# An encoder layer on eight cores: the first four output projection units run between the band's last four steps, and the norm gains are spread by TensorE

## The chip, the cores and the metric

The kernel runs on eight cores of one Trainium2 chip. Each core owns 64 of the 512 tokens and computes the whole layer for them; the weights are read by every core from the chip's memory. The time is that of one execution on the device, in microseconds (us) of the slowest core; lower is better. TensorE multiplies matrices, VectorE and ScalarE work on rows, GpSimd does a few small operations, SyncE issues nearly all transfers.

## The reference, cut to what matters

```python
u = rmsnorm(h, attn_norm_g)                      # x: 512 x 2048, float32
proj = u @ w_in                                  # q, k, v of head groups A and B (8 q heads, 2 k/v heads each)
oa = global_axial_attention(qa, ka, va, q_norm_g, k_norm_g, tabs)   # q, k normalised per head, rotated; all 512 keys
ob = window_sink_attention(qb, kb, vb, rel_bias_table, sink_logits) # 384 keys, + bias, a sink logit per head
h = h + concat(oa, ob) @ w_out
m = rmsnorm(h, mlp_norm_g)
h = h + square(relu(m @ w_up)) @ w_down          # hidden 8192
e = rmsnorm(p @ ple_w, ple_norm_g)
h = h + sigmoid(rmsnorm(h, gate_norm_g) @ w_gate) * e
return rmsnorm(h, final_norm_g)
```

## The kernel before

All weights are laid out as 186 units of 128 x 2048 float32, 1 MB each, in the order in which TensorE uses them, and stream through 20 slots in SBUF. `allocate` (line 71) gives each unit the slot that was last used earliest; twelve slots (NEAR) are free from the start, six (LATE) lie where x's transposes were and come free with units 20 to 23, two (LAST) come free after the attention. SyncE's program is one list: `load(u)` (line 285) waits until the unit that held the slot before has been used (`BEFORE[u]`), then issues one transfer of 1 MB. As the list is in order, a unit that waits for its slot holds up all transfers behind it. Small constants are put into the list behind certain units.

TensorE works through the units in this order:
- Units 0 to 19, four groups of five: one unit for keys and values of group A (`kv_unit`), then four for q (`q_unit`). The keys and values of all 512 tokens are needed by each core, in full precision: every 128-row step `keys_values(s)` (line 436) is made of three products, of the high parts of x and weight and of the cross terms, whose halves ScalarE (`x_hi`, `w_hi`) and VectorE (`x_lo`, `w_lo`) split off. There are 16 such steps, k = 0 to 15, each preceded by transposes of a block of x. Behind the last one stands `norm_sum(N_X, 1)`, the sum of squares of the core's own tokens out of `h`, from which VectorE and GpSimd make `rstd` for q.
- Units 20 to 23 (`U_KVB`): 16 steps for keys and values of group B, the band's steps, with the whole attention A between them: `transpose_ka` behind step 1, `transpose_q` behind 3, `scores` behind 4, the transposes of the probabilities behind 6 and 8, `apply_probs` behind 9 and 11. What a step used is handed back by `kv_step`; a unit is used when its fourth step is done.
- Units 24 to 39 (`U_OUT`): the output projection, one unit per 128 rows. Units 24 to 27 need the heads of the first pair only. The attention in the band stands between the first eight: `transpose_kb` behind 0, `scores` behind 1, transposes behind 4 and 5, `apply_probs` behind 6 and 7.
- then four chunks of up and down projection (the per-layer embedding's two units after the first), and 16 units of the gate.

`unit` (line 417) is four products of 64 x 512 columns; the two halves of the 2048 columns are folded onto 128 partitions. `transpose_q` turns q by a product with `turn`, which puts the second group's tokens in reverse order, as the bias rows are read skewed. On GpSimd the order is: six operations for the rotation tables with the norm gains (lines 370 to 380, they need `cos`, `sin` and `qk_gain`), two copies of the sink, the sum of bias and `valid` (line 391), `x_rstd`, `rstd` of the own tokens, `k_rstd` (404), `q_rstd` (406). VectorE's list waits for the own tokens' folded sum (line 860), then scales the keys (`ka_tok`, 866), rotates and normalises them, splits the halves of the band's steps in between, and does the same for q up to `q_tok` (919).

The gains of the per-layer embedding's norm and of the last norm are loaded as `gate` and `final_gain`, each row repeated on 64 partitions, behind the first unit that needs a slot freed after the attention (unit 50).

## Time and profile before

| | us |
|---|---|
| median of 3 runs | 642.89 (642.67 to 646.98) |
| the profiled execution | 643.08 |
| its span on the slowest core (core 2) | 641.3 |
| spans of the eight cores | 629.7 to 641.3 |
| busy in the span: TensorE / VectorE / ScalarE / GpSimd | 487.0 / 96.4 / 86.9 / 17.4 |
| moved by DMA | 203.55 MB, 317 GB/s over the span |

The span runs from a core's first instruction to its last; the time of the execution has 1.8 us around it. All times of rows below are us from the start of the span on core 2. PE is TensorE, DVE is VectorE, ACT is ScalarE, POOL is GpSimd, SPq is SyncE's queue of transfers. "L421" is line 421 of the kernel. In a timeline, neighbouring instructions of one line are put together: "x16" is their number, and one matrix product of float32 can show as two passes.

### The profile page before, as it was taken

What the parts mean: (1) busy time and instruction counts of PE and PEld (TensorE: products, weight loads), DVE (VectorE), ACT (ScalarE), POOL (GpSimd) and SP (SyncE); (2) the same over time, 40 slices, a digit from 0 to 9 for tenths busy, and PEclk for the clock granted to TensorE, in tenths of its full rate; (3) what the DMA queues carried; (4) which work ended last, traced back from release to release, by engine and by line L of the source; (5) the groups of instructions that cost most, each with busy time, mean ns of one, the idle gap of its engine ahead of it and who ended that gap; (6) DMA issues with size and microseconds to landing.
All of it is one profiled execution on the core that took longest, in us unless ns stands there. A gap on an engine that the chain in (4) does not pass through costs nothing.

```text
span 641.3 us, 4911 instructions; the slowest of 8 cores (629.7 to 641.3 us)
## 1 busy us (share of the span) xinstructions
PE 487.0 (76%) x2018; PEld 197.2 (31%) x2018; DVE 96.4 (15%) x176; ACT 86.9 (14%) x208; POOL 17.4 (3%) x23
## 2 busy tenths in 40 slices
PE   8999979799999999866667666666666667666763
PEld 4464555588343333211112111112111112112111
DVE  4242256663401000000000000000000000001002
ACT  3241335472310002000000000001000001001002
POOL 0000222100000000000000000000000000000001
PEclk9998898889888889899999999999999999999897
DMA  7999999974899999999999999999999999999981
GB/s 171 344 331 288 268 358 343 340 272 190 250 331 323 342 339 349 346 348 332 338 346 345 344 346 326 345 342 347 346 336 333 344 347 349 346 323 343 343 300 39
DMA packets 35126, 203.55 MB, mean 317 GB/s; under 512 B 4144, under 2 KB 8304, under 8 KB 11552
## 3 DMA queue, kind: packets, MB, share of 16 engines
q1 hardware_dynamic: 34944, 202.98, 93.8%
q8 instruction: 16, 0.26, 0.2%
q10 hardware_dynamic: 160, 0.26, 0.1%
q14 instruction: 6, 0.05, 0.0%
HBM read 202.68 MB, written 0.54 MB: 317 GB/s over the span
## 4 chain that ended last, share of the span: by engine, by line
DMA 58%; PE 21%; DVE 1%; ACT 1%; issue 0%; POOL 0%; SPq 0%; POOLq 0%; DVEq 0%; ACTq 0%
DMA raw<-in_weights 37%; PE bank L421 13%; DMA raw_late<-in_weights 11%; DMA raw_last<-in_weights 10%; PE bank L443 1%; PE bank L446 1%; PE bank L449 1%; PE bank L542 1%; PE bank L523 1%; PE bank L531 1%; PE bank L500 0%; SPq L289 0%; PE bank L533 0%; ACT junk L692 0%; POOL q_rstd L406 0%
## 5 line engine op out<-in xcount | busy, mean ns | idle before, releaser
L421 PE MATMUL bank<-raw,act_b 128*64 128x512 f32 x416 | 105.0, 632 | 36.6 <-DMA raw<-in_weights 35.7
L421 PE MATMUL bank<-raw,act_a 128*64 128x512 f32 x368 | 91.0, 623 | 36.9 <-DMA raw<-in_weights 36.6
L421 PE MATMUL bank<-raw_late,act_a 128*64 128x512 f32 x200 | 50.6, 630 | 24.7 <-DMA raw_late<-in_weights 24.4
L421 PEld LDWEIGHTS bank<-raw,act_b 128*64 128x64 f32 x416 | 28.0, 141 | 104.5 <-issue 62.2
L421 PE MATMUL bank<-raw_late,act_b 128*64 128x512 f32 x176 | 43.1, 615 | 16.8 <-DMA raw_late<-in_weights 16.8
L421 PEld LDWEIGHTS bank<-raw,act_a 128*64 128x64 f32 x368 | 24.2, 140 | 102.0 <-DMA raw<-in_weights 63.6
L1020 DVE TENSOR_SCALAR y<-bank,rstd 128x512 f32<-128x512 f32 x4 | 3.0, 750 | 289.3 <-PE bank L421 289.3
L792 ACT ACTIVATE y<-bank,rstd 128x512 f32<-128x512 f32 x4 | 2.8, 688 | 313.8 <-PE bank L421 313.8
L443 PE MATMUL bank<-w_hi,x_hi 128*128 128x512 f32 x112 | 35.8, 438 | 5.5 <-ACT w_hi L658 5.5
L421 PE MATMUL bank<-raw,xt 128*64 128x512 f32 x128 | 34.4, 688 | 3.8 <-DMA raw<-in_weights 3.8
L446 PE MATMUL bank<-w_lo,x_hi 128*128 128x512 f32 x112 | 32.7, 410 | 0.8 <-DVE w_lo L834 0.8
L449 PE MATMUL bank<-w_hi,x_lo 128*128 128x512 f32 x112 | 32.4, 407 | 0.0
L421 PEld LDWEIGHTS bank<-raw_late,act_a 128*64 128x64 f32 x200 | 12.8, 140 | 59.9 <-DMA raw_late<-in_weights 42.1
L834 DVE TENSOR_TENSOR w_lo<-raw,w_hi 128x512 fp32r<-128x512 f32 x32 | 21.9, 686 | 35.9 <-ACT w_hi L658 35.9
L421 PEld LDWEIGHTS bank<-raw_late,act_b 128*64 128x64 f32 x176 | 11.5, 139 | 47.4 <-DMA raw_late<-in_weights 30.0
L832 DVE TENSOR_TENSOR x_lo<-xt,x_hi 128x512 fp32r<-128x512 f32 (+1 forms) x32 | 21.9, 684 | 24.1 <-ACT x_hi L652 24.1
L443 PEld LDWEIGHTS bank<-w_hi,x_hi 128*128 128x128 f32 x112 | 20.8, 203 | 13.8 <-issue 8.3
L658 ACT ACTIVATE w_hi<-raw 128x512 fp32r<-128x512 f32 x32 | 19.8, 619 | 36.3 <-DMA raw<-in_weights 36.3
L446 PEld LDWEIGHTS bank<-w_lo,x_hi 128*128 128x128 f32 x112 | 22.5, 202 | 6.1 <-DVE w_lo L834 1.2
L449 PEld LDWEIGHTS bank<-w_hi,x_lo 128*128 128x128 f32 x112 | 22.4, 200 | 4.8
L652 ACT ACTIVATE x_hi<-xt 128x512 fp32r<-128x512 f32 (+1 forms) x32 | 18.4, 573 | 34.3 <-DVE xt L829 29.5
L421 PE MATMUL bank<-raw_last,act_a 128*64 128x512 f32 x64 | 16.0, 627 | 5.9 <-DMA raw_last<-in_weights 5.9
(137 smaller groups left out, 258.5 us busy)
## 6 DMA issues: line engine op xcount, KB each, us to landing
raw<-in_weights SPq DMA_DIRECT2D x122, 1024.0 KB, 32.8
raw_late<-in_weights SPq DMA_DIRECT2D x48, 1024.0 KB, 33.3
raw_last<-in_weights SPq DMA_DIRECT2D x14, 1024.0 KB, 33.2
raw<-in_x SPq DMA_DIRECT2D x3, 1024.0 KB, 15.2
raw<-in_weights SPq DMA_DIRECT2D x8, 256.0 KB, 14.9
raw<-in_x SPq DMA_DIRECT2D x4, 256.0 KB, 5.6
bias<-bias_scratch SPq DMA_DIRECT2D x2, 384.0 KB, 9.2
h<-in_x SPq DMA_DIRECT2D x2, 256.0 KB, 13.4
```

What stands on the lines that cost most here:

```text
L421: last = pe.matmul(bank[rows(b // 2), banks[b % 2], :], act, raw_of(u)[:, cols(b)], start=start, stop=stop)
L443: pe.matmul(bank[:, B_KV + j, :], x_hi[:, s % X_RING, j * P:(j + 1) * P], hi, start=k == 0, stop=False)
L446: pe.matmul(bank[:, B_KV + j, :], x_hi[:, s % X_RING, j * P:(j + 1) * P], lo, start=False, stop=False)
L449: last = pe.matmul(bank[:, B_KV + j, :], x_lo[:, s % X_RING, j * P:(j + 1) * P], hi, start=False, stop=k == KT - 1)
L523: pe.matmul(bank[:, S_BANK[i], 0:w], qt[:, window, 2 * n:2 * n + 2, :], keys[:, n // 2, :], start=True, stop=True).then_inc(scored, 1)
L531: last = pe.matmul(out_, in_, turn[:, 2:4, :], start=True, stop=True)
L542: last = pe.matmul(bank[:, S_BANK[2 * r], 0:2 * P], v[:, m, kv * HD:(kv + 1) * HD], pt[r % 2][:, m, :, :], start=m == 0, stop=m == tiles - 1)
L652: act.activation(x_hi[:, s % X_RING, 0:w], xt[:, k, 0:w], ACT.Copy).then_inc(x_hi_done, 1)
L658: act.activation(w_hi[:, s % W_RING, :], raw_of(u)[:, cols(s % GROUPS)], ACT.Copy).then_inc(w_hi_done, 1)
L832: dve.tensor_tensor(x_lo[:, s % X_RING, 0:w], xt[:, k, 0:w], f(x_hi[:, s % X_RING, 0:w]), ALU.subtract).then_inc(x_lo_done, 1)
L834: dve.tensor_tensor(w_lo[:, SLOT[u], cols(s % GROUPS)], raw_of(u)[:, cols(s % GROUPS)], f(w_hi[:, s % W_RING, :]), ALU.subtract).then_inc( ...
L1020: dve.tensor_scalar(y[:, COLS:FOLD], bank[:, B_UP[1], :], rstd[:, N_MLP:N_MLP + 1], 0.0, ALU.mult, ALU.max).then_inc(y_dve, 1)
```

## The change

Several things change at once:
- `out_unit(0)` to `out_unit(3)` run behind steps 12 to 15 of the band. Behind step 15 come output units 4 and 5 with `transpose_kb` between them, the band's scores, units 6 and 7, then all four transposes and both `apply_probs` in a row, and the rest. `turn_of` makes the slot allocation follow: unit 23's slots are refilled after those of output units 0 to 2.
- x's first block and unit 0 are loaded whole, not in quarters. Four more warm-up products stand ahead of the first step.
- The bias rows are loaded behind unit 23 instead of 9, in four transfers instead of two; sink and `valid` there too; `cos`, `sin` and `qk_gain` behind units 16 to 18 instead of 11 and 12; `h` behind unit 30 instead of 13; p and two gains behind 31 instead of 18.
- The own tokens' norm is taken from `x_ms`, the mean squares of all tokens, by two products behind the second of the last four q units; ScalarE no longer squares `h` for it.
- On GpSimd the sum of bias and `valid` moves behind `q_rstd`; the sink needs no copies, as it is loaded in the layout that is used.
- q is transposed with the identity; the order of tokens and heads is made by the copies out of PSUM, two per half instead of one.
- `gate` and `final_gain` are loaded as two rows each, and a product with a row of ones (`widen`) spreads each over 64 partitions, in the first up chunk; ScalarE copies the result.

```diff
+OUT_EARLY = 4
...
+def turn_of(u):
+
+    return U_OUT + OUT_EARLY - 1.5 if u == U_OUT - 1 else u
...
-        n = min((n for n in last if last[n] < u), key=lambda n: (last[n], n))
+        n = min((n for n in last if last[n] < u), key=lambda n: (turn_of(last[n]), n))
...
-            for k in range(CB):
-                part = slice(k * P, (k + 1) * P)
-                sp.dma_start(raw[:, 0, :].rearrange("p (t c) -> p t c", t=TT)[:, :, part], x_v[:, :, part]).then_inc(first_x_in[k], 16)
-                sp.dma_start(raw_of(0)[:, cols(k)], weights[0, :, cols(k)]).then_inc(first_w_in[k], 16)
-                if k == 1:
-                    load_bias_parts()
+            sp.dma_start(raw[:, 0, :].rearrange("p (t c) -> p t c", t=TT), x_v[:, :, cols(0)]).then_inc(first_x_in[0], 16)
+            sp.dma_start(raw_of(0), weights[0]).then_inc(first_w_in[0], 16)
             load_x(1)
+            load_bias_parts()
...
-                if u == 9:
-                    load_bias()
-                if u == 11:
+                if u == 16:
                     sp.dma_start(cos[:, :, :], c_cos.rearrange("(t p) c -> p t c", p=P)).then_inc(consts_in["rope"], 16)
+                if u == 17:
                     sp.dma_start(sin[:, :, :], c_sin.rearrange("(t p) c -> p t c", p=P)).then_inc(consts_in["rope"], 16)
-                if u == 12:
+                if u == 18:
                     sp.dma_start(qk_gain[:, 0, :], q_norm_g.to_broadcast([P, HD])).then_inc(consts_in["qk_g"], 16)
...
+                if u == U_OUT - 1:
+                    load_bias()
...
-                if u == 13:
+                if u == U_OUT + 6:
                     load_folded(h, x[OWN0:OWN0 + TOK, :], "h")
...
-                    load_folded(gate, ple_norm_g.to_broadcast([TOK, D]), "ple_g")
-                    load_folded(final_gain, final_norm_g.unsqueeze(0).to_broadcast([TOK, D]), "final_g")
+                    for s in range(2):
+                        first, cut = slice(s * TOK, s * TOK + 1), slice(s * FOLD, (s + 1) * FOLD)
+                        sp.dma_start(gate[first, :], ple_norm_g[:, cut]).then_inc(consts_in["ple_g"], 16)
+                        sp.dma_start(final_gain[first, :], final_norm_g.unsqueeze(0)[:, cut]).then_inc(consts_in["final_g"], 16)
...
@@ gpsimd
-            pool.wait_ge(bias_in, 32)
-            pool.wait_ge(consts_in["valid"], 16)
-            pool.tensor_tensor(bias[:, :, :], bias[:, :, :], valid[:, :].unsqueeze(1).to_broadcast([P, HEADS // 2, BAND]),
-                               ALU.add).then_inc(bias_ready, 1)
...
             pool.tensor_tensor(q_rstd[:, :], q_ms[:, :], half_power[0:TOK, 0:HEADS], ALU.pow).then_inc(q_normed, 1)
+            pool.wait_ge(bias_in, 16 * HEADS // 2)
+            pool.wait_ge(consts_in["valid"], 16)
+            pool.tensor_tensor(bias[:, :, :], bias[:, :, :], valid[:, :].unsqueeze(1).to_broadcast([P, HEADS // 2, BAND]),
+                               ALU.add).then_inc(bias_ready, 1)
@@ tensor
-                    norm_sum(N_X, 1)
...
                         unit(q_unit(n), B_Q, xt[:, n, OWN0:OWN0 + TOK], n == 0, n == KT - 1)
+                        if n == KT - 3:
+                            pe.wait_ge(x_mean, 1)
+                            for s in range(2):
+                                last = pe.matmul(bank[rows(s), B_NORM, 0:1], ident[:, 0:TOK], x_ms[:, OWN0 // P:OWN0 // P + 1],
+                                                 start=True, stop=True)
+                            last.then_inc(norm_mm, 1)
...
-                        last = pe.matmul(bank[:, B_Q[half], n * P:(n + 1) * P], q_tok[:, head * HD:(head + 1) * HD], turn[:, 0:2, :],
-                                         start=True, stop=True)
+                        last = pe.transpose(bank[:, B_Q[half], n * P:(n + 1) * P], q_tok[:, head * HD:(head + 1) * HD], ident[:, :])
...
                 if k == 11:
                     apply_probs(1)
+                if k >= KT - OUT_EARLY:
+                    out_unit(k - KT + OUT_EARLY)
...
+            out_unit(4)
+            transpose_kb()
+            out_unit(5)
+            for i in range(NA, NT):
+                scores(i)
+            out_unit(6)
+            out_unit(7)
+            transpose_probs(4)
+            transpose_probs(5)
+            transpose_probs(6)
+            transpose_probs(7)
+            apply_probs(2)
+            apply_probs(3)
+            for k in range(8, KT):
+                out_unit(k)
...
+            def widen(gain_rows, name, turns):
...
+                for s in range(2):
+                    for b in range(2):
+                        first = slice(s * TOK, s * TOK + 1)
+                        last = pe.matmul(bank[rows(s), B_DOWN[b], :], ones[first, :], gain_rows[first, cols(b)], start=True, stop=True)
...
+                    if c == 0 and k == FB // 2 + 1:
+                        widen(gate, "ple_g", 0)
+                    if c == 0 and k == FB // 2 + 4:
+                        widen(final_gain, "final_g", 1)
@@ vector
-            folded_mean(N_X)
+            dve.wait_ge(norm_mm, N_X + 1)
+            dve.tensor_copy(ms[:, N_X:N_X + 1], bank[:, B_NORM, 0:1]).then_inc(norm_mean, 1)
```

## Rows read from the trace of the kernel before

**Rows 1.** Page, part 2: 40 slices of 16 us, DMA share in tenths, GB/s.

```profile
DMA  7999999974899999999999999999999999999981
GB/s 171 344 331 288 268 358 343 340 272 190 250 331 323 342 339 349 346 348 332 338 346 345 344 346 326 345 342 347 346 336 333 344 347 349 346 323 343 343 300 39
```

**Rows 2.** Windows, core 2: window, length, then busy us of each engine, PEclk, DMA share, GB/s.

```profile
4.00:16.00 12.00, 10.47 (x47) 6.33 (x44) 5.96 (x9) 3.46 (x6) 0.00 (x0) 1.00 0.94 210
128.00:164.00 36.00, 36.00 (x153) 27.73 (x153) 17.58 (x37) 17.65 (x38) 0.00 (x0) 0.88 0.59 214
190.00:260.00 70.00, 69.07 (x284) 22.95 (x282) 4.17 (x7) 4.88 (x9) 0.55 (x1) 0.86 1.00 338
260.00:620.00 360.00, 232.11 (x966) 62.09 (x964) 6.55 (x11) 7.95 (x13) 1.08 (x2) 0.99 1.00 342
```

**Rows 3.** DMA issues: queue, count, KB of each, median us to landing.

```profile
bias<-bias_scratch SPq DMA_DIRECT2D x2, 384.0 KB, 9.2
h<-in_x SPq DMA_DIRECT2D x2, 256.0 KB, 13.4
gate<-in_ple_norm_g SPq DMA_DIRECT2D x2, 256.0 KB, 17.0
...
ident<-in_c_ident SPq DMA_DIRECT2D x1, 64.0 KB, 1.8
```

**Rows 4.** Chain of waits, TensorE, 153 to 163 us: start, us, what.

```profile
153.99 0.68 PE bank L443 x3
...
160.76 2.26 PE bank L421 x8
```

**Rows 5.** Waits of TensorE, 24 to 98 us: total, times, longest.

```profile
PE bank L421 <- DMA raw<-in_weights: 3.8, 3, 2.3
PE bank L443 <- ACT w_hi L658: 3.5, 3, 1.6
```

**Rows 6.** Timeline, TensorE: start, us, line, operation, count, idle before and its releaser.

```profile
9.78 1.17 PE L443 MATMUL bank<-w_hi,x_hi 128*128 128x512 f32 x4 [0.80 <-ACT w_hi L658]
...
98.41 0.28 PE L457 MATMUL bank<-sumsq,fold_sum 128*128 128x1 f32 x2
98.62 7.77 PE L421 MATMUL bank<-raw,xt 128*64 128x512 f32 x32
...
111.16 1.22 PE L489 MATMUL bank<-ident,ka_tok 128*128 128x128 f32 x8
...
121.09 3.11 PE L500 MATMUL bank<-turn,q_tok 128*128 128x128 f32 x16 [2.60 <-DVE q_tok L919]
```

**Rows 7.** Timeline, VectorE, 86 to 121 us.

```profile
87.30 0.69 DVE L832 TENSOR_TENSOR x_lo<-xt,x_hi 128x512 fp32r<-128x512 f32 x1 [0.83 <-ACT x_hi L652]
...
90.27 2.64 DVE L832 TENSOR_TENSOR x_lo<-xt,x_hi 128x512 fp32r<-128x512 f32 x1 [0.83 <-ACT x_hi L652]
...
100.16 1.66 DVE L866 TENSOR_SCALAR ka_tok<-bank,x_rstd 128x256 f32<-128x256 f32 x4 [1.28 <-ACT va L677]
...
119.58 1.22 DVE L919 TENSOR_TENSOR q_tok<-rope_sum,q_rstd 64x1024 f32<-64x1024 f32 x1 [1.23 <-POOL q_rstd L406]
```

**Rows 8.** Timeline, GpSimd, 72 to 120 us.

```profile
72.42 0.45 POOL L370 TENSOR_TENSOR q_cos<-cos,qk_gain 64x128 f32<-64x128 f32 x1 [71.58 <-DMA qk_gain<-in_k_norm_g]
...
74.73 1.42 POOL L379 TENSOR_TENSOR sin<-sin,qk_gain 128x256 f32<-128x256 f32 x2
...
88.85 3.51 POOL L391 TENSOR_TENSOR bias<-bias,valid 128x1536 f32<-128x1536 f32 x1 [0.81 <-DMA valid<-in_c_valid]
...
117.84 1.64 POOL L406 TENSOR_TENSOR q_rstd<-q_ms,half_power 64x8 f32<-64x8 f32 x1 [8.55 <-DVE q_ms L914]
```

**Rows 9.** Timeline, SyncE's queue: issues of weight units, 160 us.

```profile
160.79 0.33 SPq L289 DMA_DIRECT2D raw<-in_weights  x1
```

**Rows 10.** Windows of 4 us at the end of the hole, core 2.

```profile
156.00:160.00 4.00, 4.00 (x17) 3.34 (x16) 0.00 (x0) 0.00 (x0) 0.00 (x0) 0.81 0.54 225
160.00:164.00 4.00, 4.00 (x19) 1.63 (x20) 1.26 (x3) 1.60 (x4) 0.00 (x0) 0.81 0.15 49
```

More of the change, by code:

```diff
@@ L226, in build @@
         slot_in = [sem(f"slot_in{s}") for s in range(SLOTS)]
-        first_x_in, first_w_in = ([sem(f"first_{a}_in{b}") for b in range(CB)] for a in "xw")
+        first_x_in, first_w_in = ([sem(f"first_{a}_in")] for a in "xw")
         last_in = [sem(f"last_in{b}") for b in range(CB)]
@@ L281, in tr_bank, with q_part, qt_part @@
             return bank[:, B_TR[half], :].rearrange("p (j s n) -> p j s n", j=FB // 2, s=2)
+        def q_part(half, window):
+            return bank[:, B_Q[half], :].rearrange("p (j s n) -> p j s n", j=HEADS // 2, s=2)[:, :, window, ::-1 if window else 1]
+        def qt_part(half, window):
+            t = qt[:, window, half * COLS // 2:(half + 1) * COLS // 2]
+            return t.rearrange("p (i n s) -> p i s n", i=2, s=2) if window else t.rearrange("p (j n) -> p j n", n=TOK)
         @block.sync
@@ L458, in norm_sum, with keep_warm @@
                 last.then_inc(norm_mm, 1)
+            def keep_warm(n):
+                for i in range(n):
+                    pe.matmul(bank[rows(i % 2), 0, :], zeros[:, 0:TOK], zeros[:, :].unsqueeze(1).to_broadcast([P, CB, P]), start=True, stop=True)
             pe.wait_ge(zeros_ready, 1)
-            for i in range(WARM_UP):
-                pe.matmul(bank[rows(i % 2), 0, :], zeros[:, 0:TOK], zeros[:, :].unsqueeze(1).to_broadcast([P, CB, P]), start=True, stop=True)
+            keep_warm(WARM_UP)
             pe.wait_ge(consts_in["ident"], 16)
@@ L465, in _ @@
             transpose_x(1)
+            keep_warm(WARM_UP // 2)
             for k in range(KT):
@@ L522, in scores @@
                 keys, w = (kbt, BAND) if window else (kat, SEQ)
-                pe.matmul(bank[:, S_BANK[i], 0:w], qt[:, window, 2 * n:2 * n + 2, :], keys[:, n // 2, :], start=True,
+                pe.matmul(bank[:, S_BANK[i], 0:w], qt[:, window, n * P:(n + 1) * P], keys[:, n // 2, :], start=True,
                           stop=True).then_inc(scored, 1)
@@ L530, in transpose_probs @@
                     if i >= NA:
-                        last = pe.matmul(out_, in_, turn[:, 2:4, :], start=True, stop=True)
+                        last = pe.matmul(out_, in_, turn[:, :, :], start=True, stop=True)
                     else:
@@ L544, in apply_probs, with out_unit @@
                 last.then_inc(pv_done, 1)
+            def out_unit(k):
+                pe.wait_ge(o_ready, k // PAIRS + 1)
+                unit(U_OUT + k, B_OUT, act_b[:, k, :], k == 0, k == KT - 1)
             for k in range(KT):
@@ L698, in _ @@
             halves_of(KT + 5)
-            def q_bank(half):
-                return bank[:, B_Q[half], :].rearrange("p (j s n) -> p j s n", j=HEADS // 2, s=2)
-            def qt_half(half):
-                return qt[:, :, :, :].rearrange("p s j n -> p j s n")[:, half * HEADS // 2:(half + 1) * HEADS // 2]
             act.wait_ge(q_tr, 1)
-            act.activation(qt_half(0), q_bank(0), ACT.Copy).then_inc(qt_act, 1)
+            for window in range(2):
+                act.activation(qt_part(0, window), q_part(0, window), ACT.Copy).then_inc(qt_act, 1)
             halves_of(KT + 6)
@@ L787, in _ @@
             square_h(N_MLP, 2)
+            for turn_, wide in enumerate((gate, final_gain)):
+                act.wait_ge(gain_mm, turn_ + 1)
+                for b in range(2):
+                    act.activation(wide[:, cols(b)], bank[:, B_DOWN[b], :], ACT.Copy).then_inc(gain_wide, 1)
             for c in range(CHUNKS):
@@ L923, in _ @@
             dve.wait_ge(q_tr, 2)
-            dve.tensor_copy(qt[:, :, :, :].rearrange("p s j n -> p j s n")[:, HEADS // 2:HEADS],
-                            bank[:, B_Q[1], :].rearrange("p (j s n) -> p j s n", j=HEADS // 2, s=2)).then_inc(qt_dve, 1)
+            for window in range(2):
+                dve.tensor_copy(qt_part(1, window), q_part(1, window)).then_inc(qt_dve, 1)
             def find_max(i):
@@ L939, in find_max @@
                 if i >= NA:
[L940 to L941 removed]
+                    dve.wait_ge(consts_in["sinks"], 16)
+                    last = dve.tensor_scalar(neg_max[:, i:i + 1], row_max[:, i:i + 1], sink[:, 2 * n:2 * n + 1], -1.0, ALU.max, ALU.mult)
                 else:
```

99 lines of the change are left out of this document (38 added, 61 removed).

## The prediction

> **What bounds the kernel now.** I read the page's strip of 40 slices first: the DMA engines' share is 9 or more from the second slice nearly to the end, with one hole from about 128 to 164 us [rows 1]. So this is a stream of 186 weight units of 1 MB each, and the time is the stream's bytes over its rate, plus what the queues stood still. Then I read stretches of the slowest core, core 2 [rows 2]. From 260 to 620 us the share is 1.00 at 342 GB/s: one unit per 1.0486 MB / 342 GB/s = 3.07 us, with TensorE busy 232 of 360 us. In the hole the share is 0.59, so 36 x 0.41 = 14.8 us of transfer time are lost while TensorE is busy all 36 us: every slot is full, and SyncE's queue waits until TensorE hands one back. At the start, 4 to 16 us, the engines are busy (0.94) but move 210 GB/s: the pieces of x are runs of 512 bytes. After the hole the share is 1.00 up to the last units, so whatever the stream gains up to the end of the hole, or need not carry after it, comes off the time one for one. Up to the hole it is TensorE that counts: when it hands back the slots of units 20 to 23 and of the first output units.
>
> **The change, part by part.** The sum is made against the profiled execution, 643.08 us (span 641.3, so 1.8 around it, which I leave alone); the median of the runs shown, 642.89, is 0.2 below it.
>
> *Gains spread by TensorE.* `gate` and `final_gain` were four loads of 256 KB [rows 3]; now they are four of 4 KB. That is 1.032 MB less in the saturated stretch: 1.032 / 342 = 3.0 us. The spread costs TensorE eight 512-column products in the first up stage, as much as two weight units of 2.26 us [rows 4], so 4.5 us, and ScalarE four copies. I cost both at nothing: TensorE is full from 190 to 260 us, but the transfers there are at 1.00 without waiting for it [rows 2], since it frees a slot about every 2.3 us and one is filled in 3.07. If that cover were gone, 4.5 us. Bounds of the saving: 0 (were the rows hidden somewhere) and 3.8, a quarter more, should the repeated row be read more slowly than weights.
>
> *Start and order of the loads.* x's first block and unit 0 come whole, so in runs of 2 and 8 KB. The 12 us from 4 to 16 us would at full rate have been 12 x 210 / 342 = 7.4 us, so all that follows comes 4.6 us earlier. The bias rows (0.79 MB), h (0.52) [rows 3], `valid`, the sink and small constants go behind units 23 to 31 and leave the way of units 10 to 19: another 1.31 / 342 = 3.8 us or more. Between 24 and 98 us TensorE waited six times for weights, directly or through ScalarE's rounding (`w_hi`), 3.8 + 3.5 = 7.3 us, 2.3 us the longest [rows 5]. Each wait is shorter than 4.6 us, so all go. In exchange the first product, at 9.78 us [rows 6], needs 2 MB landed instead of two quarters: issue at about 1.7 us, 6.1 us of transfer, 1.8 us as the identity load took [rows 3], 0.7 for the rounding, as an `x_lo` takes [rows 7]: 10.3. The four new warm-up products, as long as one unit, end little later; I take 10.7, 0.9 us later than before. Upper bound, at the 210 GB/s of before: 1.7 + 10.0 + 1.8 + 0.7 = 14.2, 4.4 later. The value near the lower end is taken because the second slice, with x's long runs in it, moves 344 GB/s [rows 1]. The 16 key steps thus end 7.3 - 0.9 = 6.4 us earlier; bounds 2.9 and 7.3.
>
> *The own token's norm.* The folded sum stood at 98.41, right behind the last key step; VectorE began `ka_tok` at 100.16, 1.75 us behind that [rows 6, 7]. Now two small products stand behind the second of the last four q units, and VectorE still waits for them ahead of `ka_tok`. Four q units took 7.77 us [rows 6], so two are 3.9; with 0.3 for the products and 0.3 for copy and wake-up, 4.5 us. The chain through keys, rotation and q, which is VectorE's from `ka_tok` (100.16) to `q_tok` (119.58), starts 2.7 us later against the key steps. All behind it on VectorE (the halves of steps 16 to 19) moves along, and TensorE with them: it already waits 2.6 us for `q_tok` there [rows 6]. Left: 6.4 - 2.7 = 3.7.
>
> *The bias sum on GpSimd* goes from in front of `x_rstd` to right behind `q_rstd`. It takes 3.51 us, and at its old place it hit VectorE: an `x_lo` beside it took 2.64 us, where that of the step before, clear of it, took 0.69; it ended at 92.91, 0.55 us after GpSimd's end at 92.36 [rows 7, 8]. So that VectorE operation stood until GpSimd was done. At the new place the next VectorE operation is the `q_tok` product, two SBUF inputs like `x_lo`, on the chain itself: `q_rstd` ends at 119.48, `q_tok` starts at 119.58 [rows 7, 8], and GpSimd's next instruction waits for nothing by then, as bias and `valid` come behind unit 23, some four units after the q weights. GpSimd is first by about 0.1 us. I take it as blocked: `q_tok` ends at about 119.45 + 3.51 + 1.1 = 124.05 instead of 120.80, 3.25 us lost. Bounds: 0 and 3.5. Left: 3.7 - 3.25 = 0.45.
>
> The Trainium skill, page SBUF — State Buffer, section Who interferes with whom, says that a VectorE instruction with two SBUF inputs contends with a GpSimd instruction that reads SBUF, and that whoever issues first holds the shared ports for its whole instruction while the other fully blocks. The row of 2.64 us agrees; by the rule the sum below is 636.1, without it 632.9.
>
> *q turned by the identity.* The turning product took 16 passes in 3.11 us; the keys' eight plain transposes took 1.22 [rows 6]: 1.9 us less on TensorE, with nothing else running there. The copies to `qt` become two on each engine, under key step 20. So step 20 comes 0.45 + 1.9 = 2.35 us earlier, and with it all of TensorE up to step 12 of the band, which has no gap [rows 2].
>
> *Four output units among the last four steps.* Before, the queues ran dry at 158.2 (0.54 of 156 to 160); the next issue, at 160.79, moved data from 163.4 (0.15 of 160 to 164): 2.6 us from issue to flow [rows 9, 10]. After, in the same clock: step 12 ends at 153.99, and steps 13 to 15 took 6.77 us up to 160.76, 2.26 each, as long as an output unit [rows 4]. Output unit 0 ends at 156.25, so unit 38 flows from 158.85 to 161.9. Step 13 and output 1 end at 160.77: unit 39 flows from 163.4 to 166.4. Step 14 and output 2 end at 165.3: unit 40 from 167.9 to 171.0. Step 15 ends at 167.55 and frees four slots, so from 171.0 on the queues stay full. By then three units have passed; before, (171.0 - 163.4) / 3.07 = 2.48. The gain is 0.52 units, 1.6 us, not the nine us of products that moved: step 15 hands back its four slots 6.8 us later, and SyncE's queue now holds units 38 to 40, each behind one output unit, ahead of 41 to 44. Bounds 0 and 2.5. The band's remaining steps then stand close together; a wait of TensorE between them costs nothing as long as units are in flight, and the five slots freed from 167.5 to 170 are 15 us of transfer.
>
> Sum: 3.0 + 2.35 + 1.6 = 6.95. 643.08 - 6.95 = 636.1. One per cent, 6.4 us, is about what a measurement of this kernel can tell from no change, so the forecast sits close to that line.
>
> **Rivals.**
> 1. *`q_tok` isn't blocked*, as VectorE wins the 0.1 us. For: it is only 0.1. Against: GpSimd needs no signal from another engine. Time: 636.1 - 3.25 = 632.9.
> 2. *The start eats the gain.* First product near 14.2: 3.5 us lost, as from there TensorE has no waits left to give: 639.6. For: 210 GB/s in that stretch. Against: the rate right after it.
> 3. *The early output units do nothing*: three loads of one unit, each restarting an empty queue; with some 4 us from issue to flow the 0.52 units are gone: 637.7. Against: the 2.6 us measured.
> 4. *The tables come late, and it ends slower.* `x_rstd` now waits for GpSimd's six table operations (72.42 to 76.15, 3.7 us [rows 8]), and the gains they need go behind unit 18 instead of 12. Six units more, 18.4 us, less 4.6 and the bias rows' 2.3: they land near 84 and the tables are done near 88; VectorE wants `x_rstd` at about 96. From there on each us is lost, from 103 on the whole gain; with the gains landing at 106 the tables end near 110 and the time is 636 + 14 = 650. For: six more loads in line. Against: 8 us of slack.
>
> **How the numbers follow.** Forecast 0.53, own range 634 to 638 (start and clock 1 us either way, early units 0.7); rival 1 0.19; rival 2 0.12; rival 3 0.10; rival 4 0.06, of which half beyond 649. The range takes in rivals 1 to 3: 632 to 640. Faster by over 1% (below 636.5): 0.3 of the forecast's 0.53 and all of rival 1, 0.49. Slower by over 1%: half of rival 4 and something for what I don't see, 0.05. Within 1%: the rest, 0.46.
>
> **What would show it.** Right: no TensorE wait for weights between 24 and 98 us; the last key step ending near 92; a GpSimd bias operation right behind `q_rstd` with a `q_tok` of more than 4 us beside it; separate issues for units 38, 39, 40 with short gaps in the transfer share, and 1.00 from about 168 on. Wrong: `x_rstd` held by the tables, a first product beyond 12 us, a hole behind 170, or transfers idle in the up stage while TensorE spreads the gains.

## The result and the profile after

The changed kernel took 633.38 us in the median of four runs (632.05 to 634.74), the kernel before 644.0 beside it (642.67 to 646.98): ratio 0.9848 with an interval of 0.9823 to 0.9874. That is 1.5% faster, inside the range (632 to 640) and 2.7 us under the forecast of 636.1. The profiled execution took 633.73 us, its slowest core 631.9 of span (core 1). The spans of the eight cores went from 629.7–641.3 to 623.5–631.9: the slowest fell by 9.4 us, the mean by 7.6 (635.8 to 628.2), and the fastest core of before (core 0, 629.7) gained nothing (630.6). To compare like with like, the rows below are of core 2 as before: 641.3 became 631.1. The ratios and the mean spans in this document leave out executions in which one half of the chip ran clearly longer at a lower clock than the other.

The strip of 40 slices of core 2 (share in tenths, GB/s) answers to [rows 1]: the start is filled, the hole is still there.

```profile
DMA  8999999985999999999999999999999999999991
GB/s 241 339 342 337 317 278 329 317 284 190 297 327 344 350 347 346 324 338 344 346 352 340 330 336 349 349 346 333 326 339 354 346 343 342 325 341 347 342 314 45
```

Windows of core 2, columns as in [rows 2]:

```profile
4.00:16.00 12.00, 9.33 (x44) 4.85 (x41) 4.16 (x7) 2.41 (x4) 0.00 (x0) 1.00 0.99 315
128.00:164.00 36.00, 36.00 (x154) 25.97 (x153) 14.65 (x29) 15.06 (x32) 0.00 (x0) 0.92 0.68 244
...
172.00:250.00 78.00, 76.52 (x330) 28.76 (x330) 11.36 (x29) 14.27 (x33) 0.55 (x1) 0.89 1.00 342
```

From 4 to 16 us the transfers move 315 GB/s instead of 210. From 128 to 164 us the share is 0.68 instead of 0.59. For the third row the kernel before has this one, not shown ahead:

```profile
172.00:250.00 78.00, 77.07 (x322) 28.42 (x320) 7.09 (x17) 9.70 (x22) 0.55 (x1) 0.85 1.00 334
```

At a share of 1.00 in both, the same queues move 342 instead of 334 GB/s in the 78 us in which the gains were loaded. This gives an account of core 2 by bytes. Up to 172 us, in six stretches (0–20, 20–44, 44–80, 80–128, 128–172 by their rates: 207, 343, 280, 347, 231 before and 266, 340, 324, 308, 255 after), 49.27 and 51.15 MB had moved: 1.88 MB, at 342 GB/s 5.5 us ahead. From 172 to 250 us come 78 x 8 GB/s = 0.62 MB, 1.8 us, and the 1.03 MB that need not be carried are 3.0. Together 10.3; core 2's span fell by 10.2.

TensorE's timeline, core 2, answers to [rows 6]:

```profile
8.68 1.06 PE L442 MATMUL bank<-ident,raw 128*128 128x128 f32 x8 [1.83 <-DMA raw<-in_x]
...
12.45 1.16 PE L453 MATMUL bank<-w_hi,x_hi 128*128 128x512 f32 x4 [0.84 <-ACT w_hi L697]
...
91.64 3.69 PE L431 MATMUL bank<-raw,xt 128*64 128x512 f32 x16
95.16 0.23 PE L500 MATMUL bank<-x_ms,ident 128*64 128x1 f32 x4
...
119.46 1.94 PE L519 MATMUL bank<-ident,q_tok 128*128 128x128 f32 x8 [5.72 <-DVE q_tok L954]
```

TensorE's waits from 8 to 98 us, answering to [rows 5]:

```profile
PE bank L442 <- DMA raw<-in_x: 1.8, 1, 1.8
PE bank L453 <- ACT w_hi L697: 0.8, 1, 0.8
```

These two are the ones ahead of the first product; behind it no wait is left. The last key step ends at 91.64, the norm products follow at 95.16, and the query transposes begin at 119.46 instead of 121.09, after 5.72 us without work on TensorE. VectorE and GpSimd, answering to [rows 7, 8]:

```profile
95.55 1.66 DVE L901 TENSOR_SCALAR ka_tok<-bank,x_rstd 128x256 f32<-128x256 f32 x4
...
102.47 0.68 DVE L869 TENSOR_TENSOR w_lo<-raw,w_hi 128x512 fp32r<-128x512 f32 x1
...
114.96 4.36 DVE L954 TENSOR_TENSOR q_tok<-rope_sum,q_rstd 64x1024 f32<-64x1024 f32 x1 [1.23 <-POOL q_rstd L412]
```

```profile
87.13 0.89 POOL L387 TENSOR_TENSOR q_cos<-cos,qk_gain 64x128 f32<-64x128 f32 x1 [86.29 <-DMA qk_gain<-in_k_norm_g]
...
90.35 1.42 POOL L396 TENSOR_TENSOR sin<-sin,qk_gain 128x256 f32<-128x256 f32 x2
91.90 1.03 POOL L402 TENSOR_TENSOR x_rstd<-x_ms,half_power 128x4 f32<-128x4 f32 x1
95.67 0.55 POOL L406 TENSOR_TENSOR rstd<-ms,half_power 128x1 f32<-128x1 f32 x1 [2.75 <-DVE ms L895]
102.17 2.49 POOL L410 TENSOR_TENSOR k_rstd<-k_ms,half_power 128x8 f32<-128x8 f32 x1 [5.95 <-DVE k_ms L922]
113.22 1.64 POOL L412 TENSOR_TENSOR q_rstd<-q_ms,half_power 64x8 f32<-64x8 f32 x1 [8.55 <-DVE q_ms L949]
114.83 3.41 POOL L415 TENSOR_TENSOR bias<-bias,valid 128x1536 f32<-128x1536 f32 x1
```

The bias sum starts 0.13 us ahead of `q_tok`, which takes 4.36 us instead of 1.22 and ends at 119.32, 1.08 us behind the sum's end at 118.24; on all eight cores it takes 4.36 or 4.37. The tables end at 91.77 and `x_rstd` at 92.93, 2.6 us ahead of `ka_tok`; ScalarE's `va`, which `ka_tok` also needs, waits for `x_rstd` as well. SyncE's issues and the 4 us windows at the early output units, answering to [rows 9, 10]:

```profile
148.65 0.33 SPq L305 DMA_DIRECT2D raw<-in_weights  x1
...
154.31 10.91 SPq L305 DMA_DIRECT2D raw<-in_weights  x4
165.26 1.38 SPq L305 DMA_DIRECT2D raw_late<-in_weights  x3
```

```profile
144.00:148.00 4.00, 4.00 (x18) 3.28 (x17) 0.87 (x2) 1.43 (x3) 0.00 (x0) 0.90 0.06 20
148.00:152.00 4.00, 4.00 (x19) 3.39 (x18) 1.14 (x3) 1.32 (x3) 0.00 (x0) 1.00 0.54 186
152.00:156.00 4.00, 4.00 (x18) 1.97 (x17) 1.64 (x3) 1.04 (x2) 0.00 (x0) 1.00 0.80 338
156.00:160.00 4.00, 4.00 (x18) 1.99 (x17) 0.00 (x0) 0.00 (x0) 0.00 (x0) 1.00 0.84 256
160.00:164.00 4.00, 4.00 (x18) 1.95 (x17) 0.00 (x0) 0.00 (x0) 0.00 (x0) 1.00 0.72 274
164.00:168.00 4.00, 4.00 (x20) 1.44 (x18) 1.27 (x3) 1.20 (x3) 0.00 (x0) 1.00 0.95 307
```

The hole isn't closed but thinned: shares of 0.80, 0.84 and 0.72 from 152 to 164 us, where each single unit waits for one output unit, and 1.00 from 168 us on.

### The profile page after: what moved, and what is told of

Read it like the earlier page. It is cut to its first block, busy times and chain, and to the rows that moved or that the text cites. A ratio compares the mean times of both kernels' runs of the same rounds, so it can differ in the third digit from the quotient of the medians.

```text
span 631.9 us, 4945 instructions; the slowest of 8 cores (623.5 to 631.9 us)
## 1 busy us (share of the span) xinstructions
PE 487.0 (77%) x2036; PEld 198.5 (31%) x2036; DVE 98.7 (16%) x176; ACT 88.2 (14%) x211; POOL 17.0 (3%) x21
## 4 chain that ended last, share of the span: by engine, by line
DMA 60%; PE 32%; DVE 3%; issue 2%; POOL 1%; ACT 0%; SPq 0%; POOLq 0%; DVEq 0%; ACTq 0%
DMA raw<-in_weights 34%; DMA raw_late<-in_weights 21%; PE bank L431 15%; DMA raw_last<-in_weights 5%; PE bank L453 4%; PE bank L456 4%; PE bank L459 4%; PE bank L562 1%; PE bank L442 1%; PE bank L541 1%; DVE q_tok L954 1%; PE bank L635 1%; POOL k_rstd L410 0%; PE bank L553 0%; PE bank L519 0%
## 5 line engine op out<-in xcount | busy, mean ns | idle before, releaser
L431 PE MATMUL bank<-raw,act_a 128*64 128x512 f32 x384 | 93.2, 610 | 40.7 <-DMA raw<-in_weights 40.2
L431 PE MATMUL bank<-raw,act_b 128*64 128x512 f32 x400 | 99.3, 627 | 32.0 <-DMA raw<-in_weights 31.3
L431 PE MATMUL bank<-raw_late,act_a 128*64 128x512 f32 x184 | 46.7, 635 | 19.6 <-DMA raw_late<-in_weights 19.5
L431 PE MATMUL bank<-raw_late,act_b 128*64 128x512 f32 x192 | 47.5, 622 | 15.6 <-DMA raw_late<-in_weights 15.3
L453 PE MATMUL bank<-w_hi,x_hi 128*128 128x512 f32 x112 | 37.4, 454 | 3.4 <-ACT w_hi L697 3.3
L456 PE MATMUL bank<-w_lo,x_hi 128*128 128x512 f32 x112 | 34.2, 425 | 0.3 <-DVE w_lo L869 0.3
L431 PE MATMUL bank<-raw,xt 128*64 128x512 f32 x128 | 30.2, 626 | 0.0
L867 DVE TENSOR_TENSOR x_lo<-xt,x_hi 128x512 fp32r<-128x512 f32 (+1 forms) x32 | 20.4, 638 | 23.1 <-ACT x_hi L691 23.1
```

The source lines that it names most:

```text
L431: last = pe.matmul(bank[rows(b // 2), banks[b % 2], :], act, raw_of(u)[:, cols(b)], start=start, stop=stop)
L453: pe.matmul(bank[:, B_KV + j, :], x_hi[:, s % X_RING, j * P:(j + 1) * P], hi, start=k == 0, stop=False)
L456: pe.matmul(bank[:, B_KV + j, :], x_hi[:, s % X_RING, j * P:(j + 1) * P], lo, start=False, stop=False)
L867: dve.tensor_tensor(x_lo[:, s % X_RING, 0:w], xt[:, k, 0:w], f(x_hi[:, s % X_RING, 0:w]), ALU.subtract).then_inc(x_lo_done, 1)
```

## The experiments

All kernels compute the whole layer. They ran in three groups, each on one chip beside the kernel before. The cores of one program are granted different clocks, and not the same ones in each execution, so beside the ratio I use the mean span of the cores whose mean granted clock lay between 0.92 and 0.945 ("at equal clock"; the number of such core spans in brackets; the standard error of such a mean is 0.4 to 1.1 us). It is a clock over the whole span; that of a single stage can still differ.

| group, kernel | ratio to before | span at 0.92–0.945, us |
|---|---|---|
| 1: before | | 645.1 (12) |
| after_again | 0.9869 [0.9838, 0.99] | 638.2 (19) |
| gains_loaded | 0.9945 [0.9923, 0.9966] | 642.8 (21) |
| bias_behind_qt | 0.9822 [0.9797, 0.9846] | 635.1 (10) |
| outs_back | 0.9873 [0.9852, 0.9894] | 638.6 (19) |
| 2: before | | 642.1 (113) |
| start_quarters | 0.9806 [0.9767, 0.9846] | 631.4 (38) |
| w0_quarters | 0.9948 [0.992, 0.9976] | 634.9 (29) |
| norm_first | 0.9873 [0.9827, 0.9919] | 633.0 (32) |
| best | 0.9762 [0.9715, 0.981] | 627.6 (32) |
| 3: before | | 638.4 (29) |
| after_c3 | 0.9832 [0.979, 0.9874] | 627.7 (22) |
| bias_norm | 0.9804 [0.972, 0.9889] | 624.4 (6) |
| bias_norm_quarters | 0.9733 [0.9694, 0.9772] | 624.4 (6) |
| bias_norm_outs_back | 0.9758 [0.9715, 0.9801] | 624.4 (14) |

**The changed kernel again** (after_again, after_c3), unaltered, as the control of groups 1 and 3.

> The changed kernel as it is, as the measure for the three beside it on the same chip. Both theories: about 633.4 us, 9 to 11 below the kernel before, with q_tok blocked to 4.4 us on every core and 5 to 6 us of TensorE idle in front of its transposes.

> The changed kernel unaltered, beside three of its variants on one chip. Theory A (its gain is in the two loads and in the front): ratio to the kernel before 0.983 to 0.989, as in its two earlier comparisons (0.9848 and 0.9869); transposes of the queries at 119 to 126 us by the granted clock of the core, with 4 to 6 us without work on TensorE ahead of them. Rival (what was gained belongs to the chips of those comparisons): ratio above 0.995.

0.9869 and 0.9832 against 0.9848 at first: the gain holds in three comparisons, and the rival of after_c3 falls. after_again's forecast was missed in part: by the ratio it is 8.5 us under the kernel before (650.7 on that chip) and not 9 to 11, and TensorE stands 4.2 to 5.8 us ahead of the transposes; `q_tok` takes 4.36 us on every core, as expected.

**Gains loaded as before** (gains_loaded):

```diff
-                    for s in range(2):
-                        first, cut = slice(s * TOK, s * TOK + 1), slice(s * FOLD, (s + 1) * FOLD)
-                        sp.dma_start(gate[first, :], ple_norm_g[:, cut]).then_inc(consts_in["ple_g"], 16)
...
+                    load_folded(gate, ple_norm_g.to_broadcast([TOK, D]), "ple_g")
+                    load_folded(final_gain, final_norm_g.unsqueeze(0).to_broadcast([TOK, D]), "final_g")
...
-                        widen(gate, "ple_g", 0)
```

> Only the gains go back to four loads of 256 KB with the row repeated 64 times, without the spread on TensorE. Theory A: repeated rows move more slowly than weights, so the loads cost more than their bytes: 4.8 us slower than the changed kernel, with 172 to 250 us at 334 to 336 GB/s instead of 341. Theory B (my sum): only their bytes, 1.03 MB, count: 3.0 us slower at an unchanged rate. Theory C: the loads were hidden, below 1 us.

The ratios differ by 0.0076, of 650.7 us (the median of before in this group) 4.9 us; at equal clock it is 4.6, with a standard error of 0.8. Window rows of core 2, after_again and then gains_loaded:

```profile
172.00:250.00 78.00, 76.80 (x335) 28.36 (x336) 9.72 (x26) 14.04 (x33) 0.55 (x1) 0.90 1.00 333
```

```profile
172.00:250.00 78.00, 73.75 (x328) 27.54 (x324) 7.71 (x20) 9.99 (x23) 0.55 (x1) 0.91 1.01 325
```

At the same share of 1.00 (1.01) the stretch with the repeated rows moves 325 instead of 333 GB/s; the mean of the eight cores is 326 instead of 334. In 78 us this is 0.62 MB, 1.9 us at 334 GB/s, which with the 3.0 us of the bytes makes 4.9. So these loads cost more than their bytes, theory A, and the spread by TensorE costs nothing that shows. Whether that is due to the row read 64 times or to the 64 SBUF rows that each load fills was not separated by a run.

**Bias sum behind the query transposes** (bias_behind_qt):

```diff
+            pool.wait_ge(qt_dve, 2)
             pool.wait_ge(bias_in, 16 * HEADS // 2)
```

> GpSimd's sum of bias and valid waits for the copies to qt, when VectorE has 3.7 us without work. Theory A: q_tok was blocked by it, so q_tok falls to 1.2 us, the band's step 4 comes 3.1 us earlier and the time falls by about 3 us to 630.3. Theory B: the freed time is given back, as TensorE, which no longer stands still for 6 us there, is granted the lower clock more after it: 0 to 1.5 us gained.

The ratio falls by 0.0047, 3.1 us, and the span at equal clock by 3.1 as well (standard error 0.9). GpSimd, VectorE and TensorE of core 2:

```profile
116.48 3.43 POOL L416 TENSOR_TENSOR bias<-bias,valid 128x1536 f32<-128x1536 f32 x1 [4.20 <-DVE qt L961]
```

```profile
112.38 1.22 DVE L955 TENSOR_TENSOR q_tok<-rope_sum,q_rstd 64x1024 f32<-64x1024 f32 x1 [1.23 <-POOL q_rstd L412]
```

```profile
113.75 1.06 PE L520 MATMUL bank<-ident,q_tok 128*128 128x128 f32 x8 [2.65 <-DVE q_tok L955]
```

`q_tok` is back at 1.22 us and TensorE stands 2.65 instead of 5.8 us. On all eight cores `q_tok` takes 1.22 us. The mean start of the transposes over the eight cores is 116.6 instead of 119.8, while the norm products ahead of them stand at the same mean, 95.4, in both. The block by GpSimd is thereby shown, and its price; that the time is given back, theory B, does not show.

**Output units back behind the band** (outs_back, on top of the changed kernel):

```diff
-OUT_EARLY = 4
+OUT_EARLY = 0
...
+            for k in range(KT):
+                pe.wait_ge(o_ready, max(2, k // PAIRS + 1))
+                unit(U_OUT + k, B_OUT, act_b[:, k, :], k == 0, k == KT - 1)
+                if k == 0:
+                    transpose_kb()
```

> The output units go back behind the band's steps, in the order of the kernel before, with the slot order of before; all else as changed. Theory A (my sum): 1.6 us slower than the changed kernel, as unit 38 waits until the last band step. Theory B: the early units bring more than that because they keep three single loads flowing, 3 us or more. Theory C: nothing, below 0.7 us.

No difference that can be told: 0.0004 in the ratio, where each ratio's interval is 1.4 to 2 us to either side, and 0.4 us at equal clock with a standard error of 0.7. Windows of core 2, whose clock was 1.00 here in both, after_again first:

```profile
148.00:152.00 4.00, 4.00 (x20) 2.36 (x18) 1.99 (x4) 2.36 (x5) 0.00 (x0) 1.00 0.65 223
152.00:156.00 4.00, 4.00 (x19) 2.10 (x17) 0.44 (x1) 0.00 (x0) 0.00 (x0) 1.00 0.98 309
156.00:160.00 4.00, 4.00 (x19) 2.10 (x17) 0.00 (x0) 0.00 (x0) 0.00 (x0) 1.00 0.95 285
160.00:164.00 4.00, 4.00 (x19) 2.02 (x17) 0.29 (x1) 0.87 (x3) 0.00 (x0) 1.00 0.84 264
```

```profile
148.00:152.00 4.00, 4.00 (x19) 3.30 (x19) 2.37 (x4) 1.48 (x3) 0.00 (x0) 1.00 1.00 414
152.00:156.00 4.00, 4.00 (x19) 2.69 (x19) 0.14 (x1) 0.72 (x2) 0.00 (x0) 1.00 0.02 8
156.00:160.00 4.00, 3.93 (x21) 1.41 (x18) 1.69 (x4) 0.98 (x3) 0.00 (x0) 1.00 0.88 332
160.00:164.00 4.00, 4.00 (x16) 1.80 (x18) 2.91 (x9) 1.35 (x4) 0.00 (x0) 1.00 1.02 348
```

With the early units the loss is spread over several stretches (0.65, 0.98, 0.95, 0.84: 2.3 us lost of 16), without them it stands in one (1.00, 0.02, 0.88, 1.02: 4.4 lost), but it is over earlier. The share is a poor measure here: from 128 to 180 us this core loses 6.3 us by it in after_again and 8.3 in outs_back, yet moves 14.83 and 14.76 MB, as rate and share part in single windows (285 GB/s at 0.95, 414 at 1.00). Over the eight cores 51.1 MB have moved by 172 us in the mean, against 50.5 in outs_back: 0.6 MB, 1.8 us. From the start of the query transposes to the end of the span it is 517.3 us on the mean of eight cores in after_again, 518.3 in outs_back. So the early units are worth something between nothing and 2 us; theories A and C both stand, and the 3 us of theory B do not show.

**The start in quarters, unit 0 in quarters** (start_quarters, w0_quarters): x's first block and unit 0, or unit 0 alone, in four transfers of 128 or 512 columns with a semaphore each; start_quarters also leaves out the four added warm-up products. The three small loads from which the bias rows are made (`load_bias_parts`) stay behind the second block of x; the kernel before has them between the quarters.

```diff
-            sp.dma_start(raw_of(0), weights[0]).then_inc(first_w_in[0], 16)
+            for b in range(CB):
+                sp.dma_start(raw_of(0)[:, cols(b)], weights[0, :, cols(b)]).then_inc(first_w_in[b], 16)
```

> The changed kernel with x's first block and unit 0 in quarters again and without the four new warm-up products. Theory A: the two sides of the new start cancel, as in the profile after (first product at 12.5 to 14.9 us instead of 9 to 11, no waits later): 0 to 1 us off the changed kernel; first product near 10, waits of about 3 us for units 3 to 5 back. Theory B (my sum: 0.9 us lost at the first product, 4.6 us won for all that follows): 2 us or more slower.

> Only unit 0 in quarters of columns, x's block whole: ScalarE can round the first quarter some 2 us before the whole unit has landed. Theory A: TensorE has no wait for weights after its first product, so the first product 1.5 to 2 us earlier is 1.5 to 2 us off the time. Theory B: x's block is what is late; first product and time unchanged, below 0.5 us.

Their ratios (0.9806, 0.9948) suggest 9 us between two kernels that differ by little; at equal clock it is 3.5 us. This group had no control, and which cores had the lower clock changed from kernel to kernel, so I take no verdict from it alone. The trace of start_quarters shows what its earlier start runs into: the first product comes at 9.24 to 11.63 us, and no wait of 3 us for a unit comes back (the longest through ScalarE's rounding is 0.8), but on cores 0, 1, 3, 5 and 6 TensorE waits 0.9 to 4.9 us for the last of the bias parts (`mask_row`).

**Norm products ahead of the last four query units** (norm_first), and that with the bias edit and unit 0 in quarters (best):

```diff
-                        unit(q_unit(n), B_Q, xt[:, n, OWN0:OWN0 + TOK], n == 0, n == KT - 1)
-                        if n == KT - 3:
+                        if n == KT - 4:
...
+                        unit(q_unit(n), B_Q, xt[:, n, OWN0:OWN0 + TOK], n == 0, n == KT - 1)
```

> The two products of the own tokens' norm stand ahead of the last four q units instead of behind the second. Theory A: ka_tok no longer waits for them but for x_rstd on GpSimd; it begins about 1.7 us instead of 3.9 us behind the last key step and the time falls by 2.2 us. Theory B: the table operations on GpSimd (ending 0 to 2 us around the last key step) take the place of that wait, and less than 1 us is won.

> The three together: bias sum behind the copies to qt, norm products ahead of the q units, unit 0 in quarters. Theory A: the gains add up as long as the transfers stand still somewhere: 3 + 2.2 + 1.7, about 7 us below the changed kernel. Theory B: with the bias sum moved, the transfer share of 128 to 172 us was already 0.86 to 1.00, so TensorE no longer sets the time and the rest is hidden: 4 to 5 us below the changed kernel, with a share near 1.00 from 20 us to the end.

In the group without a control norm_first can't be priced by its time. Its trace shows two cases: on cores 0 to 5, whose key steps ended at 97.6 to 99.2 us, `ka_tok` starts 0.7 to 0.9 us behind the last key step, where the changed kernel has 3.9 (theory A). On cores 6 and 7, whose key steps ended at 86.3 to 86.5, it starts 5.6 and 3.1 us behind, as it waits for `x_rstd` behind the tables (theory B). best, at 0.9762, lies under both later ratios of the unaltered changed kernel, and its interval overlaps only that of after_c3; as these ratios come from different chips, that prices nothing.

**Three variants beside the control** (bias_norm: the bias edit and the norm edit; the other two add the quarters of start_quarters or take the early units away):

> Two edits: the bias sum on GpSimd waits for the query transposes, and the norm products go ahead of the last four query units. Theory A (TensorE's hole ahead of the query transposes is made of the two VectorE steps behind the norm products and of the bias sum that blocks q_tok; with four units of 1.22 us over the norm chain nothing of it is left but some 1 us): transposes begin 4 to 6 us earlier than in the changed kernel on cores of the same granted clock, time 4 to 6 us under the changed kernel's, ratio to the kernel before about 0.978. Rival B (the freed slots are filled no sooner, the transfers behind set the end): transposes earlier, but time within 1.5 us of the changed kernel. Rival C (the bias sum is now late for the band's first step): a wait of 1 to 3 us on GpSimd's sum at the first band step, half of the gain lost.

> As bias_norm, and the x block and unit 0 each come in four quarters of 128 columns, each with a semaphore of its own, without the extra warm-up transposes behind the first ones. Theory A (the first product waits for the last byte of a whole transfer, so quarters bring it from 12.5 us to 10 to 11 us, and every later step with it): first product at 9.5 to 11.5 us, time 1.5 to 2.5 us under bias_norm. Rival B (TensorE is only started earlier and then waits for weights, as the transfers bring no byte sooner): first product earlier, norm products at the same time, time within 1 us of bias_norm. Rival C (less warming up, a lower granted clock in the first steps): key steps 0 to 2 longer by 1 us or more.

> As bias_norm, and the first four output units go back behind the band, slots refilled in the order of the kernel before. Theory A (the early units free four slots of 1 MB earlier, which the transfers between 144 and 156 us use; their idle share there was 0.06 and 0.54): with the hole nearly gone the band begins earlier and the idle stretch of the transfers lies before the early units, time 1 to 2.5 us over bias_norm. Rival B (the early units do nothing that shows, as in outs_back alone): time within 1 us of bias_norm. Rival C (the units only push the band's end back): bias_norm_outs_back 1 us or more faster.

bias_norm: the transposes begin at 111.3 instead of 115.6 us on the mean of six cores each (2 to 7) that were granted 1.00 in the key stage, and the span at equal clock falls by 3.3 us (by 3.6, 623.0 to 619.4, on cores above 0.97); each of the two means of bias_norm has only six core spans, and the ratio's interval is too wide to show it. No engine waits for the bias sum, so rival C falls. Theory A's 4 to 6 us are reached at the transposes but not in the time, and core 2 shows one reason why the transposes gain no more, in the timelines of GpSimd, ScalarE and VectorE:

```profile
86.33 1.41 POOL L396 TENSOR_TENSOR sin<-sin,qk_gain 128x256 f32<-128x256 f32 x2
87.87 1.03 POOL L402 TENSOR_TENSOR x_rstd<-x_ms,half_power 128x4 f32<-128x4 f32 x1
```

```profile
88.99 1.57 ACT L714 ACTIVATE va<-bank,x_rstd 128x256 f32<-128x256 f32 x4 [3.29 <-POOL x_rstd L402]
```

```profile
89.60 1.66 DVE L902 TENSOR_SCALAR ka_tok<-bank,x_rstd 128x256 f32<-128x256 f32 x4 [2.50 <-ACT va L714]
```

GpSimd is with the tables until 87.74 and only then makes `x_rstd`, until 88.90; ScalarE's `va` has waited 3.29 us for it, and `ka_tok` 2.50 us for the first `va`. The `x_ms` that `x_rstd` needs had been ready at 86.39, so about 1.4 us of this are the tables': on such a core they are the next bound, and on cores 3 to 7 `ka_tok` waits 2.51 to 4.68 us in the same way.

bias_norm_quarters: the first product comes at 9.35 to 11.09 us on cores 0, 2, 4 and 6, in bias_norm at 12.52 to 13.53. TensorE on core 0 and then on core 4:

```profile
10.55 1.17 PE L456 MATMUL bank<-w_hi,x_hi 128*128 128x512 f32 x4
```

```profile
20.45 1.87 PE L486 MATMUL bank<-onehot,table 32*8 32x512 f32 x2 [4.80 <-DMA mask_row<-in_c_mask]
```

But TensorE is then held up again. On cores 0, 1, 3, 4 and 6 it waits 1.1 to 4.8 us for the bias parts, which in this variant come behind eight quarters and a whole block of x; on core 0 also 0.9 us for a weight unit. The norm products stand at 85.8 to 86.8 us on cores 0, 2, 5 and 7, with 1.1 us of that wait or none, as on cores 2 to 7 of bias_norm (86.0 to 87.8); on cores 1, 3, 4 and 6, with 3.8 to 4.8 us of it, they come at 89.2 to 90.1. So rival B is right that the earlier start is spent in waits for later loads, though not mainly for weights. What an earlier first product would bring with the bias parts loaded sooner was not run, and rival C can't be told from this wait: the two key-step products behind it (0.57 granted from 22 to 26 us on core 4) are slow on a core that has just stood still. On cores above 0.97 the span is 621.9 us (42) against 619.4 (6). Its ratio is the lowest of all, 0.9733, but the intervals of the three variants overlap, and it comes with the clock: 42 of its 48 core spans had a clock of 0.97 or more, in bias_norm 6 of 16. Whether the edit had a part in that, or the moment, stays open.

bias_norm_outs_back: 624.4 against 624.4 at equal clock, 620.0 (18) against 619.4 above 0.97. Rival B: the early units do nothing that shows, here either. But in this variant a core at 1.00 has hardly a hole left (core 6 of bias_norm loses 0.7 us by the shares from 128 to 180 us), so it does not price them in the changed kernel. The 0.06 and 0.54 in the expectation are busy shares, not idle ones.

## Why the prediction came out as it did

The direction was right and the size was short: 6.95 us predicted, 9.4 measured between the two profiled executions and 9.8 by the ratio. The 633.38 lies inside the whole range but 0.6 us outside the forecast's own (634 to 638), and nearer to rival 1 (632.9), whose mechanism is false here: `q_tok` was blocked on every core. By the number alone the wrong rival would have won; that the miss stayed in the range is in part luck.

- **Gains: mechanism right, term mis-sized.** Predicted 3.0 (bounds 0 and 3.8), measured 4.6 to 4.9, outside the bounds. "1.032 / 342 = 3.0" prices bytes; gains_loaded shows a lower rate in that stretch as well. The upper bound named this reason and gave it too little. With the front, below, this is what the sum lacked.
- **Start and order of the loads: end right, steps not.** No wait for weights is left and the last key step ends at 91.64, predicted near 92. But the first product comes at 12.45, not 10.7, since ScalarE's rounding waited for unit 0 until 11.68, where the working (1.7 + 6.1 + 1.8) had it landed at 9.6. From 1.7 to 11.6 us the transfers moved 252 GB/s, not 342:

```profile
11.68 0.63 ACT L697 ACTIVATE w_hi<-raw 128x512 fp32r<-128x512 f32 x1 [0.85 <-DMA raw<-in_weights]
```

  A first product beyond 12 us was one of the signs named for being wrong; on the eight cores it came at 12.45 to 14.91. That the key steps still ended in time has one reason in the rows: TensorE's granted clock in 20–44 and 44–80 us was 0.91 and 0.89, against 0.88 and 0.87 before. Another is only argued: a later first product need not be paid one for one ("7.3 - 0.9"), as bias_norm_quarters started 2 us earlier on cores 0 and 2 and lost it in waits by the norm products. No run put the order of the loads back, so how much of the front it brought is not shown.
- **Own-token norm: right.** `ka_tok` starts 3.9 us behind the last key step, predicted 4.5, before 1.75.
- **Bias sum: right, shown by its removal.** Predicted 3.25, measured 3.1 by the ratio and 3.2 by the start of the transposes. The rule cited from the Trainium skill, page SBUF — State Buffer, section Who interferes with whom, agrees here: 4.36 us beside GpSimd's 3.41. On the page the full block is said of VectorE's two-port modes, and the contention of two SBUF inputs stands beside it; that the block is full for `q_tok` too is shown by its 4.36 us. Rival 1 falls.
- **Transposes by the identity: size off.** 1.94 us instead of 3.11, so 1.2 and not 1.9: here, behind 5.72 us without work, TensorE does them at a granted clock of 0.50, its 1.2 GHz level:

```profile
116.00:120.00 4.00, 0.54 (x3) 0.57 (x4) 4.00 (x3) 0.00 (x0) 2.24 (x1) 0.76 1.02 316
120.00:124.00 4.00, 4.00 (x14) 3.42 (x13) 2.20 (x5) 1.59 (x4) 0.00 (x0) 0.50 1.00 291
```

  On all eight cores of the changed kernel's profile they take 1.94 us, behind 4.2 to 5.8 us of standing; on all eight of bias_behind_qt, behind 1.1 to 2.7 us, 1.06 or 1.07. So the bias sum cost some 0.9 us there too. The length of the standstill alone doesn't decide: core 3 of bias_norm stood 1.97 us and took 1.94.
- **Early output units: not settled.** Predicted 1.6 (0.52 units), measured 0.4 at equal clock, 1.0 from the transposes to the end, 1.8 by the bytes moved up to 172 us: neither zero nor 1.6 can be excluded. Rival 3 had them at nothing, with another reason (a slow restart of the queue). The working took 0.81 as the clock of the band's end; on core 2 it was 1.00 from 148 us on. What the windows show is that three single units at shares of 0.72 to 0.84 take the place of one empty stretch that is over sooner.
- **Tables: a bound on some cores.** On core 2 `x_rstd` is done 2.6 us ahead of `ka_tok`, where I had given 8 of slack. In after_c3, the same kernel, `ka_tok` waits on cores 2 to 7, granted 1.00 in the key stage, 0.5 to 2.5 us for `va` and so for `x_rstd` behind the tables. GpSimd and VectorE of its core 2:

```profile
89.89 1.02 POOL L402 TENSOR_TENSOR x_rstd<-x_ms,half_power 128x4 f32<-128x4 f32 x1
```

```profile
91.61 1.66 DVE L901 TENSOR_SCALAR ka_tok<-bank,x_rstd 128x256 f32<-128x256 f32 x4 [0.56 <-ACT va L713]
```

  So rival 4 had a true part: the faster the key steps run, the more the late tables take back. It did not turn the result.

By the mean over the eight cores, transposes start 2.6 us earlier (121.2 to 118.6; predicted 0.45), and from there to the end it is 5.0 us less (514.7 to 509.7): 1.2 for the transposes and 4.7 for the gains would be 5.9, which leaves nothing for the early units; but the standard error of such a difference is about 1 us. The pieces, 2.6 + 1.2 + 4.7 = 8.5, stand against 7.6 for the mean of the cores and 9.4 for the slowest: the sum was short by the gains and by the front, and long by the transposes and perhaps by the early units. On core 2 the front closes: the key steps end 6.8 us earlier (predicted 6.4), the later norm costs 2.2 (2.7) and the block of `q_tok` 3.1 (3.25), which leaves 1.5 of the 1.6 us by which the transposes start earlier. Why the front gave 2 us more than the working in the mean of the cores is only in part shown (the clock differs between the executions).

## What to carry to other kernels

Price a constant that is loaded with repeated rows above its bytes (here 4.6 to 4.9 us instead of 3.0), and spread it on the chip where TensorE has room. Before moving a two-input GpSimd operation, look at which VectorE instruction stands beside its new place: behind the next hand-over it cost nothing that shows. Units moved into a hole of the transfers pay only by the bytes that the whole stretch then moves: add those up on all cores, and trust neither the time from one issue to the next nor the shares alone. And when a start is made earlier, look at what the engine needs next: here it was a small load further back in the line.

## What the runs showed of the hardware that was not expected

**Pairs of cores at two clocks.** In one execution of after_c3, from 44 to 80 us, core 0 and then core 2:

```profile
core 0 of [0, 1, 2, 3, 4, 5, 6, 7], span 640.2 us
...
44.00:80.00 36.00, 36.00 (x151) 22.97 (x151) 14.39 (x21) 13.08 (x30) 0.00 (x0) 0.81 0.96 317
```

```profile
core 2 of [0, 1, 2, 3, 4, 5, 6, 7], span 627.9 us
...
44.00:80.00 36.00, 36.00 (x174) 22.27 (x174) 13.62 (x20) 12.14 (x30) 0.00 (x0) 1.00 0.97 318
```

Both are busy all 36 us, with 151 and 174 products; cores 0 and 1 stood at 0.81, the six others at 1.00. The norm products come at 102.22 on core 0 and 90.62 on core 2, and the pair sets the time (640.2 and 640.3). The Trainium skill, page TensorE: Matmul & The Clock Gate, section Part 1: The HAM clock gate (the "warmup" mystery), has a limit of 13/16 that takes a whole die; here two cores of a die had it and two had not, so the measurement decides. Comparisons of a few us need the clock of each core beside them.

**Not every GpSimd operation blocks VectorE.** `k_rstd` (102.17, 2.49 us for eight elements a row) reads two SBUF inputs, and a `w_lo` with two SBUF inputs that starts at 102.47 inside it takes 0.68 us, its usual time. Other cores of the same profile show the same. The rule that the later one fully blocks holds for the bias sum of 3.41 us here, not for this power; why is not shown.
